# Expert layers on 64-column tiles of two experts, with float32 weights as loaded, from two DMA queues

### What does this kernel compute?

```python
def hier_moe(x, w_rg, b_rg, w_re, b_re, w_gate, w_up, w_down):   # 4 groups x 4 experts, float32
    g_prob = softmax(t @ w_rg + b_rg)
    g_val, g_idx = lax.top_k(g_prob, 1)                  # one group per token
    ...
    e_val, e_idx = lax.top_k(e_logits, 2)                # two experts of that group
    combine = (group_w[:, :, None] * within[:, None, :]) # [T, 4, 4], two nonzero per token
    for g in range(4):
        hg = silu(einsum('td,edf->tef', t, w_gate[g])) * einsum('td,edf->tef', t, w_up[g])
        y = y + einsum('tef,efd->td', hg * combine[:, g, :, None], w_down[g])
```

### What does the change do?

The slots are now per expert: 64 for each, and two experts side by side make one 128-slot tile (a pair). Each matmul of a pair uses a 64-column stationary tile: the first expert writes PSUM partitions 0 to 63, the second 64 to 127. Operands are plain float32: no split of weights or of the gathered tokens, so one matmul stands where three fp32r ones stood. The routing weight is put into the scatter matrix. A step is one unit of both experts of a pair; a layer has 8 pairs and 16 steps. The first expert's weights come by SyncE's queue, the second's by GpSimd's; there are buffers for two steps, which share memory with the staging and split buffers and with activations that are free then. The fallback, for an expert with more than 64 tokens, is rewritten (`every`, not shown).

```diff
+        def load_expert(queue, m, v, i):
+            q, u = v // HALVES, v % HALVES
+            step, last = STEPS * m.moe + v, m.wide - 1
+            n = MOE_UNITS * m.moe + 2 * HALVES * q + HALVES * i + u
+            for p in range(WP):
+                if v >= HALVES:
+                    queue.wait_ge(used_mw[i], WP * (step - HALVES) + p + 1)
+                elif u:
+                    queue.wait_ge(used_w, WP * last + p + 1)
+                elif i:
+                    queue.wait_ge(split_lw, WP * last + p + 1)
+                queue.dma_start(moe_wide(u, i)[:, p * PIECE:(p + 1) * PIECE],
+                                dram["wide"][m.wide + n, p, :, :]).then_inc(landed_mw[i][u][p], 16)
...
@@ SyncE
+                if s.kind == "residual" and moe_of(s) is not None:
+                    for i in range(1, blocks):
+                        load_wide(s.wide + i, moes=m.moe)
+                        if i == s.halves:
+                            sp.wait_ge(turned, 4 * PLAN[PLAN.index(s) + 2].turn)
+                            load_expert(sp, m, 0, 0)
...
+                elif s.kind == "gated" and s.moe is not None:
+                    for v in range(STEPS):
+                        if v:
+                            load_expert(sp, s, v, 0)
@@ GpSimd
+                if s.kind == "gated" and s.moe is not None:
+                    for v in range(STEPS):
+                        load_expert(pool, s, v, 1)
@@ TensorE, sparse
-                        for k in range(KP):
-                            c = KP * p + k
-                            w, x = slice(c * WIDE, (c + 1) * WIDE), KC * (g % 2) + c
-                            mm = three(bank[4][:, :], xhv[:, x, 0:P], xlv[:, x, 0:P], high_w[:, w], low_w[:, w],
-                                       c == 0, c == KC - 1)
...
+                def wide(v):
...
+                    for p in range(WP):
+                        if v and p == 1:
+                            turn_hidden(v - 1)
+                        for i in range(2):
+                            pe.wait_ge(landed_mw[i][u][p], 16 * (PAIRS * s.moe + q + 1))
                         for k in range(KP):
                             c = KP * p + k
+                            for i in range(2):
+                                half = slice(i * SLOTS, (i + 1) * SLOTS)
+                                mm = pe.matmul(bank[4 + v % 2][half, :], moe_x(q)[:, c * P:(c + 1) * P][:, half],
+                                               moe_wide(u, i)[:, c * WIDE:(c + 1) * WIDE], start=c == 0, stop=c == KC - 1)
+                                if k == KP - 1:
+                                    mm.then_inc(used_mw[i], 1)
...
+                def down(v):
...
+                    for p in range(DP):
+                        for i in range(2):
+                            pe.wait_ge(landed_md[i][u][p], 16 * (PAIRS * s.moe + q + 1))
+                        for side in range(2):
+                            for i in range(2):
+                                half = slice(i * SLOTS, (i + 1) * SLOTS)
+                                mm = pe.matmul(bank[side][half, :], qk[:, HIDDEN0 + p * P:][:, half],
+                                               moe_down(u, i)[:, p * PIECE + side * WIDE:][:, 0:WIDE],
+                                               start=u == 0 and p == 0, stop=u == HALVES - 1 and p == DP - 1)
...
                 gather(0)
+                for v in range(STEPS):
+                    q = v // HALVES
+                    wide(v)
+                    if v:
+                        down(v - 1)
+                    if v % HALVES == 0:
+                        if q + 1 < PAIRS:
+                            gather(q + 1)
+                    elif q:
+                        scatter(q - 1)
+                turn_hidden(STEPS - 1)
+                down(STEPS - 1)
+                scatter(PAIRS - 1)
```

More of the change, by code:

```diff
@@ L138, in gated @@
     def gated(units, moe, last=False):
-        add("gated", what=dict(units=units, moe=moe, last=last), wide=units, out=units, down=units, h=1)
+        n = units if moe is None else 0
+        add("gated", what=dict(units=units, moe=moe, last=last), wide=n, out=n, down=n, h=1)
     def softmax(heads, comps, chunks, dv, causal, width, which, layer, v_blocks=2, chunk=0):
@@ L234, in kept, with moe_of, moes_ahead @@
     return n
+def moe_of(s):
+    m = PLAN[PLAN.index(s) + 3]
+    return m.moe if m.kind == "gated" else None
+def moes_ahead(n):
+    return sum(p.kind == "gated" and p.moe is not None and p.wide <= n for p in PLAN)
 def after(s):
@@ L258, in build @@
         stage_d = sb("stage_d", DP * PIECE)
+        with ExitStack() as experts:
+            pair_w = [experts.enter_context(nc.sbuf_tensor(f"pair_w{i}", [P, WP * PIECE], F32)) for i in range(2)]
+            pair_d = [experts.enter_context(nc.sbuf_tensor(f"pair_d{i}", [P, DP * PIECE], F32)) for i in range(2)]
         high_w, low_w = sb("high_w", WP * PIECE, F32R), sb("low_w", WP * PIECE, F32R)
@@ L638, in keep_z @@
[L638 to L657, removed]
-                keep_gathered(0)
[L660 to L674, removed]
@@ L675, in sparse, with keep_gathered @@
-                hidden(MOE_UNITS - 1)
-                keep_z(GROUPS - 1)
+                steps = STEPS * s.moe
+                def keep_gathered(q):
+                    act.wait_ge(way.gathered, 3 * q + 1)
+                    if q >= 2:
+                        for i in range(2):
+                            act.wait_ge(used_mw[i], WP * (steps + HALVES * (q - 1)))
+                    act.activation(moe_x(q)[:, 0:WIDE], bank[2][:, :], ACT.Copy).then_inc(way.x_left, 1)
+                    act.wait_ge(way.gathered, 3 * q + 3)
+                    if q >= 3:
+                        act.wait_ge(way.scattered, 4 * (q - 2))
+                    act.activation(slots(q), bank[7][:, 0:S], ACT.Copy).then_inc(way.slots_kept, 1)
@@ new lines, in keep_z, with silu @@
+                def keep_z(q):
+                    for i in range(2):
+                        act.wait_ge(used_md[i], DP * (steps + HALVES * (q + 1)))
+                    if q:
+                        act.wait_ge(way.scattered, 4 * q)
+                    act.activation(z_half(0), bank[0][:, :], ACT.Copy).then_inc(way.z_left, 1)
+                def silu(v):
+                    for i in range(2):
+                        act.wait_ge(used_mw[i], WP * (steps + v + 1))
+                    if v:
+                        act.wait_ge(way.gated, v)
+                    act.activation(qk[:, GATED0:GATED0 + FU], bank[4 + v % 2][:, 0:FU], ACT.Silu).then_inc(way.silu, 1)
@@ new lines, in hidden @@
+                def hidden(v):
+                    act.wait_ge(way.turned, v + 1)
+                    if v:
+                        for i in range(2):
+                            act.wait_ge(used_md[i], DP * (steps + v))
+                    act.activation(qk[:, HIDDEN0:HIDDEN0 + FU], bank[6][:, 0:FU], ACT.Copy).then_inc(way.kept, 1)
+                keep_gathered(0)
+                for v in range(STEPS):
+                    q = v // HALVES
+                    if v:
+                        hidden(v - 1)
+                    silu(v)
+                    if v % HALVES == 0:
+                        if q:
+                            keep_z(q - 1)
+                        if q + 1 < PAIRS:
+                            keep_gathered(q + 1)
@@ new lines, in sparse, with every @@
+                hidden(STEPS - 1)
+                for p in range(WP - 2):
+                    next_wide(s, p)
+                keep_z(PAIRS - 1)
+                for p in range(WP - 2, WP):
+                    next_wide(s, p)
+            def every(s):
+                way = ways[s.moe]
+                steps = STEPS * s.moe
+                with act.Fori(0, PAIRS) as q:
+                    for u in range(HALVES):
+                        for i in range(2):
+                            n = 2 * u + i
+                            act.wait_ge(used_mw[i], WP * (steps + HALVES * q + u + 1))
+                            for t in range(T):
+                                act.activation(y[:, t * FU:(t + 1) * FU], bank[4 + t][:, 0:FU], ACT.Silu)\
+                                    .then_inc(way.silu, 1)
+                            act.wait_ge(way.turned, 2 * HALVES * q + n + 1)
+                            act.activation(qk[:, 0:T * FU], bank[6][:, :], ACT.Copy).then_inc(way.kept, 1)
+                for p in range(WP):
+                    next_wide(s, p)
@@ L1054, in residual @@
                 scale(nxt, 0)
-                for p in range(WP - 2):
-                    low_wide(s.wide + 1 + i, p)
+                dense = moe_of(s) is None
+                if dense:
+                    for p in range(WP - 2):
+                        low_wide(s.wide + 1 + i, p)
                 keep_early(nxt)
-                if not after(nxt).early:
+                if dense and not after(nxt).early:
                     low_wide(s.wide + 1 + i, WP - 2)
```

(205 more changed lines are left out.)

314 lines of the change are left out of this document (138 added, 176 removed).

### What does the profiler show before the change?

How to read it: one execution, slowest core, us unless ns; L and a number is a source line. 1 busy time by engine, 2 the same in 40 slices (tenths; PEclk the granted TensorE clock), 3 DMA queues, 4 the chain that set the end, 5 groups by cost and what they waited for, 6 DMA issues and landing times.

```text
span 2835.1 us, 38950 instructions
## 1 busy us (share of the span) xinstructions
PE 2673.9 (94%) x12618; PEld 2188.7 (77%) x12618; DVE 1765.9 (62%) x2440; ACT 1445.8 (51%) x2041; POOL 59.7 (2%) x86
## 2 busy tenths in 40 slices
PE   8997999998899979999999989999999999999998
PEld 6876777777777757788887878788778887778786
DVE  5646898856788966656455555645554555565654
ACT  4544676644666755544444434544544544544543
POOL 0000000000000010000000000000000000000000
PEclk9998999999999989999999999999999999999999
DMA  7544998834688964345553305555453654443653
GB/s 246 178 161 165 343 337 311 329 134 141 229 313 318 345 232 159 124 149 191 187 178 126 119 30 186 167 196 179 161 169 130 215 179 149 159 136 127 207 189 107
DMA packets 149961, 546.03 MB, mean 193 GB/s; under 512 B 17031, under 2 KB 17232, under 8 KB 149720
## 3 DMA queue, kind: packets, MB, share of 16 engines
q1 hardware_dynamic: 144664, 526.04, 53.7%
q0 software_dynamic: 4912, 17.43, 2.1%
q10 hardware_dynamic: 272, 1.05, 0.1%
HBM read 543.39 MB, written 2.63 MB: 193 GB/s over the span
## 4 chain that ended last, share of the span: by engine, by line
PE 82%; DVE 9%; ACT 4%; issue 3%; DMA 1%; POOL 1%; DVEq 0%; POOLq 0%; ACTq 0%; SPq 0%
PE bank L1689 24%; PE bank L1691 23%; PE bank L1690 23%; DVE low_w L906 3%; PE bank L1767 2%; PE bank L1887 1%; PE bank L2142 1%; DMA stage_w<-in_wide 1%; PE bank L1900 1%; DVE low_d L912 1%; PE bank L2188 1%; PE bank L2204 1%; DVE y L958 1%; PE bank L2112 1%; ACT tmp L742 1%
## 5 line engine op out<-in xcount | busy, mean ns | idle before, releaser
L906 DVE TENSOR_TENSOR low_w<-stage_w,high_w 128x1024 fp32r<-128x1024 f32 x784 | 944.3, 1221 | 403.1 <-ACT high_w L537 376.0
L1689 PE MATMUL bank<-high_w,xh 128*128 128x512 f32 x2624 | 1057.3, 403 | 37.2 <-DVE xl L919 10.4
L1691 PE MATMUL bank<-high_w,xl 128*128 128x512 f32 x2624 | 1032.2, 393 | 0.0
L1690 PE MATMUL bank<-low_w,xh 128*128 128x512 f32 x2624 | 1031.6, 393 | 0.0
L537 ACT ACTIVATE high_w<-stage_w 128x1024 fp32r<-128x1024 f32 x784 | 822.2, 1058 | 235.3 <-PE bank L1691 205.9
L1689 PEld LDWEIGHTS bank<-high_w,xh 128*128 128x128 f32 x2624 | 498.7, 190 | 158.2 <-issue 41.8
L1691 PEld LDWEIGHTS bank<-high_w,xl 128*128 128x128 f32 x2624 | 498.3, 190 | 107.7
L1690 PEld LDWEIGHTS bank<-low_w,xh 128*128 128x128 f32 x2624 | 499.6, 190 | 98.5 <-issue 0.5
L912 DVE TENSOR_TENSOR low_d<-stage_d,high_d 128x1024 fp32r<-128x1024 f32 x216 | 255.5, 1222 | 46.5 <-ACT high_d L544 46.5
L1689 PE MATMUL bank<-high_d,hidden_h 128*128 128x512 f32 x576 | 224.9, 390 | 2.8 <-DVE low_d L912 2.8
L1691 PE MATMUL bank<-high_d,hidden_l 128*128 128x512 f32 x576 | 224.3, 389 | 0.0
(11 more groups left out here) (256 smaller groups left out, 1858.2 us busy)
## 6 DMA issues: line engine op xcount, KB each, us to landing
stage_w<-in_wide SPq DMA_DIRECT2D x784, 512.0 KB, 4.7
stage_d<-in_down SPq DMA_DIRECT2D x216, 512.0 KB, 4.6
gain<-in_gains POOLq DMA_DIRECT2D x19, 512.0 KB, 4.8
skew<-bias_dram POOLq DMA_DIRECT2D x1, 1536.0 KB, 15.0
h<-in_x SPq DMA_DIRECT2D x2, 512.0 KB, 4.4
proj<-in_hg_consts POOLq DMA_DIRECT2D x1, 1024.0 KB, 6.7
proj<-skew POOLq DMA_DIRECT2D x1, 1024.0 KB, 12.6
tmp<-in_mem POOLq DMA_DIRECT2D x1, 1024.0 KB, 7.1
```

Source lines behind the costliest of these rows:

```text
L906: vec.tensor_tensor(low_w[:, w], stage_w[:, w], high_w[:, w].bitcast(F32), ALU.subtract)\
L1689: pe.matmul(o, hi, wh, start=start, stop=False)
L1690: pe.matmul(o, hi, wl, start=False, stop=False)
L1691: return pe.matmul(o, lo, wh, start=False, stop=stop)
```

### What were the times without the change?

| | |
|---|---|
| median of 3 runs | 2837.89 us (2836.75 to 2838.09) |
| the profiled execution | 2836.96 us, span 2835.1 us |
| TensorE busy in the span | 2673.9 us (94%) |
| VectorE, ScalarE busy | 1765.9 us (62%), 1445.8 us (51%) |
| read from HBM | 543.39 MB, mean 193 GB/s |
| expert layers, about | 255 to 567 us and 742 to 1030 us |

### What did the forecast say?

TensorE sets the pace, with transfers close behind; both limits meet near 245 us a layer, plus some 8 us, saving about 52 us a layer, 104 in all: 2735 us, range 2695 to 2825.

### Did it help?

Faster: a run takes 5.0% less time than it did.

The kernel takes 2694.07 us (median of 4 runs, 2687.75 to 2696.36) where it took 2837.32 us beside them: a ratio of 0.9499, 95% interval 0.9473 to 0.9524, 143 us less. The profiled execution has a span of 2685.9 us. 2735 us were forecast, with 2695 as the low end: the direction was right, and the gain was larger than forecast, with the median 0.9 us under that low end.

A forecast was written before the change was run, and what follows sets the result against it.

The forecast's parts named there:

- TensorE's sum: Expert layers: 22 us of matmuls, 4 gather, 4 scatter, 1.5 transposes: 30 to 32 us a pair, 240 to 255 for eight.
- The rival: Expert layers: column halves run one after the other, 400 to 440 us a layer, near 3070 us; slower had chance 0.17.
- The transfer rate: Expert weight loads: best stretches moved 357 to 381 GB/s with engines full, 264 to 282 us for a layer's 100.7 MB.
- the length of the second layer: Second expert layer before the change, taken as 288 us, beside 312 us for the first.
- a forecast of 253 us a layer: Each expert layer: both limits meet near 245 us, plus some 8 us of last scatter and stalls.
- the sum as written: Both expert layers, 312 and 288 us before: about 52 us saved a layer, 104 in all.
- the two limits: Expert layers: TensorE at 240 to 255 us and transfers at 231 to 247 us, lying close together.
- their meeting point: Expert layers: TensorE's time and the transfers' time both come near 245 us.
- the last scatter and stalls: Expert layers: some 8 us added to 245 us, for the last scatter and stalls where the limits collide.
- The early loads: Buffers fill with 12.6 MB during residual, norm and router; 88 MB are left, 231 to 247 us.
- The work taken off ScalarE and VectorE: Expert layers: taking the weight splits off both engines saves nothing by itself, since neither set the pace.

### Why was the prediction right in direction and short in size?

**The main cause.** Two experts' 64-column matmuls run on TensorE at once. Four units of expert weights took 39.4 us in three passes each (315 us a layer over 8). They take 29.6 us now when TensorE waits for no load, and 30.8 us as the kernel stands. The single float32 matmul is no gain by itself: alone it takes about 0.87 us (it is two records, and nine in a row took 4.08 us), three fp32r passes of that shape 0.68 us (0.227 us each). It pays because two run in the time of one. Changing only the order of the matmuls, so that neighbours mostly no longer lie in different column halves, brought 2844 us, the whole gain undone (2836 us before), although part of the overlap was still there.

**TensorE's sum came out close.** Forecast were 30 to 32 us a pair of experts, worked out from one float32 matmul at 0.85 to 0.95 us, a gather and a scatter. With the loads of all but two steps left out, a pair took 29.57 us. The rival, the halves one after the other and near 3070 us, did not come about: paired records start 0.01 us apart.

**The transfer rate was set too low.** The prediction took 357 to 381 GB/s, the means of two 20 us windows of the kernel before, as the limit "with the engines full", since the DMA share there was 1.01. The changed kernel moved 409 GB/s from 280 to 440 us, and the kernel before had itself reached 404 to 419 GB/s in slices of 3.5 us. In the changed kernel the number of pieces outstanding sets the rate: with one queue and no more than three pieces of 512 KB it fell to 314 GB/s and 2811 us. Unheld, with an estimated 11 to 13 outstanding (409 GB/s times the 14.6 to 16.6 us from issue to landing, over 512 KB), it took 2694.7 us from one queue and 2694.1 us from two. Extra work on ScalarE and VectorE left the rate at 408 GB/s. The Trainium skill (HBM Reference, Specifications (TRN2)) gives about 425 GB/s for a core that streams alone; the 409 GB/s here lie under it, and above the forecast's figure.

What held the older windows at 357 to 381 GB/s stays open, as no run of the kernel before was made for it. Each piece could be issued only when VectorE had split the last one in its place, so few were outstanding (landing 5.6 us after issue). But TensorE was busy 19.9 and 19.7 of the 20 us there. By estimate it could use no more than 385 GB/s, as a 512 KB piece feeds two matmuls of three passes at 0.227 us. So the windows may show what TensorE asked for.

**The step that cost most was the length of the second layer.** The prediction compared a forecast of 253 us a layer with 312 us (255 to 567) and 288 us (742 to 1030). The second window began inside the layer: its first weight matmul starts at 721.3 us and its last add to h ends at 1036.7 us, 315 us, like the first layer's (253.4 to 569.6, 316 us). That left out 27 us of possible gain there, and 4 us in the first layer. The first weight matmul to the last add now takes 244 us (253.8 to 497.8), not 253, which is 18 us more in two layers. Against that, the sum as written gives 300 - 253 = 47 us a layer and was put at 52, which by luck took back 10 us of the shortfall: 27 + 4 + 18 - 10 = 39 us, from the 104 us forecast to the 143 measured.

The 9 us a layer below 253 come from TensorE and not from a milder collision of the two limits. The prediction put their meeting point at 245 us and 8 us on top for the last scatter and stalls. Without the later loads the stretch took 235 us (255.9 to 490.4), and the loads at 30.8 us a pair beside TensorE's 29.6 cost 8.0 and 9.5 us a layer on top, about the size allowed.

**The early loads were rightly named, and are worth less than their bytes.** The prediction took 12.6 MB off the stream, which at 409 GB/s is 31 us a layer. With the first loads held back until the router is through, the layers were 12.6 and 13.6 us longer, and the kernel took 2713.5 us, 19 us more. TensorE bounds what early loads can bring: without the later loads the first layer still took 263.6 us between the norm passes, where it took 284.1 us with the first loads held back, so no more than 20.5 of the 31 us could be won there. The trace of the changed kernel shows this bound at work: the full buffers stand waiting for TensorE (248 GB/s from 255 to 272 us).

**What does not count by itself.** The second queue brings nothing (2694.7 us without it). The work taken off ScalarE and VectorE shortened nothing at the old pace, which TensorE set; but the new pace needs it. VectorE was busy 267.7 us in the window of 255 to 567 us, some 33.5 us for four units, which is more than the 30.8 us that they take now (an estimate; the splits together with the halves side by side were not run).

### What carries over to other kernels?

A transfer rate seen beside a DMA share of 1 is not yet a limit: read it in short slices too, ask whether the engines it feeds could have used more, and count the pieces outstanding (rate times the time from issue to landing, over the size of a piece). Here narrow stationary tiles paid when neighbours in the order of the matmuls lay in different column halves; an order by expert gave the gain back. And before a saving is counted against a window, fix both ends of the window at the same instruction in each occurrence of the stage.

### What did the runs show of the hardware?

Two float32 matmuls of 128x512 on 64-column tiles start 0.01 us apart and take 0.86 us together, at full clock. One queue with an estimated 11 pieces of 512 KB outstanding moved 409 GB/s, the same as two queues; with at most three pieces it moved 314 GB/s at a DMA share of 0.92.
